# Reordering the first tile pair of a hybrid decoder step: running sums, block turns, a fold wait and a small norm

**Profile.** How to read it: one execution, slowest core, us unless ns; L and a number is a source line. 1 busy time by engine, 2 the same in 40 slices (tenths; PEclk the granted TensorE clock), 3 DMA queues, 4 the chain that set the end, 5 groups by cost and what they waited for, 6 DMA issues and landing times.

```text
span 714.7 us, 12654 instructions; the slowest of 8 cores (708.9 to 714.7 us)
## 1 busy us (share of the span) xinstructions
PE 679.7 (95%) x3726; PEld 327.9 (46%) x3726; DVE 488.1 (68%) x834; ACT 351.8 (49%) x821; POOL 216.2 (30%) x414
## 2 busy tenths in 40 slices
PE   6779799889999999999999999999999999999996
PEld 5544344545554454444444444444444444444442
DVE  4586656588885346798878477877776367888624
ACT  4472534577774123877633333766631145666421
POOL 2072100477773000455421000454420001443300
PEclk9999999999999999999999999999999999999999
DMA  8899962699779577999998552999996334960002
GB/s 200 209 153 173 202 132 50 116 156 160 132 121 164 113 194 157 172 191 194 181 150 148 191 150 43 196 164 163 152 149 108 118 104 81 160 117 0 4 30 88
DMA packets 40469, 98.01 MB, mean 137 GB/s; under 512 B 17086, under 2 KB 17470, under 8 KB 40402
## 3 DMA queue, kind: packets, MB, share of 16 engines
q0 software_dynamic: 18288, 66.59, 58.1%
q1 hardware_dynamic: 21970, 30.35, 14.2%
q10 hardware_dynamic: 144, 0.26, 0.1%
HBM read 150.36 MB, written 10.01 MB: 224 GB/s over the span
## 4 chain that ended last, share of the span: by engine, by line
PE 84%; DMA 8%; DVE 4%; issue 2%; ACT 2%; POOL 0%; DVEq 0%; SPq 0%; ACTq 0%; POOLq 0%
PE G L611 52%; PE G L944 13%; PE G L945 13%; DMA w_down_sb<-w_str 2%; DMA wslot<-w_str 2%; PE TR L611 2%; PE G L1182 1%; DMA x1b<-xp 1%; DMA w_down_sb<-xp 1%; DMA aT<-hbuf 1%; PE TR L567 1%; DVE w_down_sb L806 1%; PE G L898 1%; PE G L899 1%; ACT hbuf L496 0%
## 5 line engine op out<-in xcount | busy, mean ns | idle before, releaser
L1009 ACT ACTIVATE arena<-G,cst_sb 128x512 f32<-128x512 f32 x176 | 135.2, 774 | 75.6 <-PE G L611 75.2
L611 PE MATMUL G<-aT,wslot 128*128 128x512 bf16 x736 | 164.8, 381 | 1.3 <-DVE arena L1047 0.8
L1038 DVE SCALAR_TENSOR_TENSOR arena<-G,cst_sb,arena 128x512 f32<-128x512 f32 x176 | 124.0, 747 | 42.5 <-ACT Esave L1014 37.9
L611 PE MATMUL G<-aT,sm_arena 128*128 128x512 bf16 x672 | 146.8, 379 | 0.3 <-issue 0.2
L1047 DVE SCALAR_TENSOR_TENSOR arena<-G,cst_sb,arena 128x512 f32<-128x512 f32 x176 | 125.5, 744 | 4.9 <-DVE OFp L1045 0.5
L944 PE MATMUL G<-w_down_sb,actT 128*128 128x512 bf16 x330 | 125.1, 379 | 0.0
L945 PE MATMUL G<-w_down_sb,actT 128*128 128x512 bf16 x330 | 125.1, 379 | 0.0
L1018 POOL TENSOR_TENSOR actT<-arena 128x512 bf16<-128x512 f32 x88 | 95.5, 1085 | 82.2 <-ACT arena L1016 64.9
L611 PEld LDWEIGHTS G<-aT,wslot 128*128 128x128 bf16 x736 | 71.0, 98 | 84.8 <-issue 4.2
L611 PEld LDWEIGHTS G<-aT,sm_arena 128*128 128x128 bf16 x672 | 65.5, 98 | 79.3 <-issue 1.2
L496 ACT ACTIVATE hbuf<-x1b 128x1024 bf16<-128x1024 f32 x29 | 30.7, 1057 | 132.9 <-DVE x1b L907 110.6
(11 more groups left out here) (175 smaller groups left out, 763.9 us busy)
## 6 DMA issues: line engine op xcount, KB each, us to landing
wslot<-w_str POOLq DMA_DIRECT2D x58, 512.0 KB, 7.3
sm_arena<-w_str POOLq DMA_DIRECT2D x50, 512.0 KB, 7.5
x1b<-xp SPq DMA_DIRECT2D x13, 512.0 KB, 4.6
yp<-x1b SPq DMA_DIRECT2D x12, 512.0 KB, 3.0
w_down_sb<-w_down POOLq DMA_DIRECT2D x11, 512.0 KB, 9.1
xrot<-xp SPq DMA_DIRECT2D x10, 512.0 KB, 6.5
w_down_sb<-w_str POOLq DMA_DIRECT2D x4, 512.0 KB, 20.3
w_out_sb<-w_out POOLq DMA_DIRECT2D x4, 512.0 KB, 16.8
```

Of the source, the lines that this page charges most:

```text
L611: ins = e.matmul(out_ap, lhsT=wslot[slot][:, k, half * 128:(half + 1) * 128], rhs=rhsT[:, k, c0:c0 + ncols], start=(k == 0), stop=(k == nk ...
L1009: P.op("act", lambda e, tp=tp, g=g, c=c, h=h: e.activation(out=tp[:, h, 2:514], in_=G[g][:, :], func=AF.Identity, scale=cc(C_FW + 3 * c), ...
L1038: P.op("dve", lambda e, g=g, c=c, h=h: e.scalar_tensor_tensor(out=tp[:, h, 1:513], in0=G[g][:, :], scalar=cc(C_FW + 3 * c + 1), in1=tp[:, ...
```

**Starting point.**

| | before |
|---|---|
| time, median of 3 runs | 716.99 us (716.89 to 717.26) |
| profiled execution: time | 716.27 us |
| profiled execution: span of the slowest core (core 5) | 714.7 us |
| spans of the 8 cores | 708.9 to 714.7 us |
| TensorE matmul busy | 679.7 us (95%) |
| VectorE busy | 488.1 us (68%) |
| ScalarE busy | 351.8 us (49%) |
| GpSimd busy | 216.2 us (30%) |
| core 5, 160 to 230 us: TensorE busy | 70.0 of 70 us |
| core 5, 230 to 400 us: TensorE busy | 169.8 of 170 us |
| core 5, 400 to 715 us: TensorE busy | 308.2 of 315 us |

**Computes.**

```python
# head group A: trailing means over 2/4/8/16 positions of u (cumulative sums), minus the token
a = einsum('btgc,gcd->btgd', pooled_mean(u) - u, w_pool) * pool_scale
# head group B: short gated convolution
b = gb * causal_dwconv3(gc * v, conv_w)
x = x + concat(a, b) @ w_out                       # out projection, 1024 -> 1024
h = rmsnorm(x); up = causal_dwconv3(h @ w_up) + bias   # 2 x 2816
x = x + (silu(gate) * val) @ w_down
y = rmsnorm(x)                                     # after the last layer
```

**Change tried.** For tile 1 (`T`), the adds and the mean of a running sum no longer run at the end of a pair's post-processing; `flush` is called by hand. Group 3 runs after `fold(3)`, group 2 after `fold(0)`, group 1 before tile 0's fourth out projection block, group 0 at the place where it was. The first out projection block of tile 0 is given to TensorE in two parts, the last two of its eight row groups (7 and 0) apart, so that only the second part asks for `w_out` group 0. Tile 0's stage 2 norms scale on VectorE and no longer on ScalarE. The last two blocks of tile 1's first norm are turned together, behind the matmuls of one pair. The small columns of pair 1 get a main PSUM bank, tile 0's group 3 mean comes after pair 1 and not before it, and in stage 3 the small columns' scale and turn stand between the two halves of slot 1, before the activations of that slot.

```diff
-        U_AT = ({3: (2.5, 1, 4), 2: (3, 2, 5), 1: (5, 4, 8), 0: (7, 7, 8)}, {3: (1,), 2: (2,), 1: (4,), 0: (8,)},
+        U_AT = ({3: (2.5, 1, 4), 2: (3, 2, 5), 1: (5, 4, 8), 0: (7, 7, 8)}, {3: (3,), 2: (2,), 1: (1,), 0: (0,)},
                 {3: (0,), 2: (1,), 1: (4,), 0: (7,)})
...
-                gsm = self.smalls(slot, pi in (2, 3)) if small else None
+                gsm = self.smalls(slot, pi in (1, 2, 3)) if small else None
...
-                self.flush(pi)
                 if s != 1:
+                    self.flush(pi)
                     self.run_late()
...
             return norm_transpose(x1[r], 128, [("x1", r)], hb, hk, aT, i * 128, C_G2, [("aT", k, i) for k in range(8)],
-                                  act_scale=(s == 0), dma=(s >= 1 and i < 3))
+                                  dma=(s >= 1 and i < 3))
 
         def s2_block(s, i):
             gab = (galloc(), galloc())
-            s2_mm(s, i, S2_KORDER, True, True, gab)
+            if (s, i) == (0, 0):
+                s2_mm(s, i, S2_KORDER[:6], True, False, gab)
+                s2_mm(s, i, S2_KORDER[6:], False, True, gab)
+            else:
+                s2_mm(s, i, S2_KORDER, True, True, gab)
             return s2_post(s, i, gab)
...
                 for half in range(2):
                     mm_feat(slot, half, aT, akeys, TW, G[gs[half]][:, :], gs[half])
+                    if small and j == 1 and half == 0:
+                        hook(1)
                 if small and j == 1:
                     rest = post(j, gs, None)
-                    hook(1)
                     small_A(0, small_mm(slot0))
...
         nt[1].step()
+        S.pair(ws[1], False)
         S.flush(2.5)
-        S.pair(ws[1], False)
...
         S_pair()
-        nt[2].step()
-        S.mid = nt[3].step
+        S.mid = lambda: (nt[2].step(), nt[3].step())
         S_pair()
...
         fold(3)
         S.flush(8)
+        T.flush(3)
         fold(2)
...
         fold(0)
+        T.flush(2)
         n2 = [s2_block(0, 0)]
...
         n2[1].step()
+        T.flush(1)
         n2.append(s2_block(0, 3))
...
         gab_s = s2_small_mm(n2[3].step)
-        T.flush(8)
+        T.flush(0)
```

**Effect.** Change in run time: -0.66%.

The changed kernel takes 712.61 us where the kernel before takes 717.2 (medians, 20 runs of each side by side): ratio 0.9934, 95% interval 0.992 to 0.9948, that is 3.7 to 5.7 us less.

The account below looks back on a forecast made before the run. TensorE was taken to set the end from 62 us. Gains of 6.8 us and up to 1.11 us, less 2.4 us for VectorE's load, gave minus 5.5 us: 711.5 us, between 707.5 and 715.5.

Parts of the forecast that it names:

- tile 1's running sums taken out of the way of two evictions: TensorE, 74 to 91 us: adds moved behind VectorE's evictions remove stalls of 1.49 and 1.97 us and 1.53 us of lower clock.
- the 6.8 us: Gain expected between 74 and 91 us on TensorE: stalls of 1.49, 1.97 and 1.80 us plus 1.53 us of slowed matmuls.
- the clock term of 1.53 us: After the two VectorE stalls, eight matmuls take 3.42 us instead of 1.89 at granted clock 0.57; 1.53 us to be gained.
- The fold wait of 1.80 us: TensorE's stall for the fold's last copy, 1.80 us; the split block's first twelve matmuls, about 2.6 us, should cover it.
- The scales on VectorE, counted as a cost: Tile 0's scales load VectorE among the out projections, where TensorE already waits 0.75 us twice; part of 2.4 us off.
- The small norm's 1.11 us: Stage 3: the small norm's turn inside slot 1 removes up to 1.11 us of TensorE stall.
- The 2.4 us taken off for VectorE's load: Gain that may return as longer waits, from scales and two sums among the out projections and at stage 3's start.
- The moves before the folds, counted as zero: Before 62 us, where TensorE waits for weights from DMA: block turns and tile 0's group 3 mean bring zero.
- The feared way to the other side, 719 us: Group 3's sums delay banks for tile 1's fourth pair; TensorE waits 4 us longer, clock falls, 719 us; slower given 0.08.

**Why the time came out near the forecast, and for other reasons.**

The forecast was 711.5 us, 5.5 less; measured were 712.61, 4.6 less by the medians. The size was right and the main term of its sum was wrong. That the total came near is luck: 5.0 us were booked for moving the running sums, which brought nothing, while the scales, booked as a cost, brought 1.9 us, and the split brought more than was counted.

- **What made the kernel faster.** Two parts, the split of the first out projection (2.95 us) and the norm scales on VectorE (1.87), and a third of 1.22 us, the small norm inside a slot. With the split alone undone the kernel took 0.9970 of the time before in place of 0.9934; with the scales alone put back on ScalarE 0.9964; with the running sums alone put back 0.9921, as fast as with them moved. From the first fold matmul to stage 3 TensorE needed 46.58 us before and 42.38 after (mean of 8 cores); 45.33 without the split, 44.25 without the scales, 42.57 without the moved sums. Some of that is clock: from the folds to stage 3 the granted clock is 1.00 on all eight cores of the changed kernel, while without the split a wait of 3.66 us left six cores at the lower clock for a time, and without the scales a wait of 2.14 us left four.
- **The step that failed: tile 1's running sums taken out of the way of two evictions should have given 1.49 + 1.97 us of stalls and 1.53 us of lower clock, 5.0 of the 6.8 us.** The stalls did vanish. But VectorE had the sums still to do, and in the changed kernel they moved on to other waits: 1.30 us before the first out projection, and 0.40 and 1.40 us before turns of tile 0's norm. With the sums alone put back, the stretch up to the out projections grew by 2.35 us (10.28 to 12.63) and the out projections shrank by 2.16 (32.10 to 29.94). Moved alone, in the kernel before, the sums gained nothing either (ratio 0.9997, 0.9968 to 1.0027), but in another way: the wait for the fold's last copy grew from 1.80 to 3.66 us, and after it the clock fell to its lower level on seven of the eight cores, so that the out projections took 33.93 us where they had taken 31.80. On the one core that kept the upper clock they took 31.91. The forecast followed the work to the place that it left and not to the place where it arrived.
- **Also in that step: the clock term of 1.53 us was read from one core.** Eight matmuls of tile 1's fourth pair, or the eight before them, took 3.1 to 3.5 us instead of 1.89 on three of the eight cores (3 and 5 after the stall of 1.97 us, 2 after a first stall of 2.80); on the others 1.89 after stalls of 1.97 to 2.06. Those three needed 15.7 to 16.1 us from the folds to the out projections, the others 13.7 to 14.5. The core that the page shows was one of the three. Over all eight cores these matmuls lost about 0.5 us, an estimate: 1.21, 1.60 and 1.53 us on three cores, shared among eight.
- **The fold wait of 1.80 us: right mechanism, mis-sized in both directions.** The split did hide the wait for the last copy, but the first part then waited 1.30 us for ScalarE's copies of the fold of group 1. Ahead of these stands ScalarE's copy of `u` for tile 1's group 1, which writes the buffer that group 3 used, so it waited 3.50 us for the moved group 3 sums. When those sums came 0.29 us sooner, the out projection came 0.29 us sooner; that the whole 1.30 us hangs on them was not tried. Without the split, that delay made the wait 3.66 us; so the split was worth 2.95 us with the sums moved (2.14, together with the moves before the folds, with sums and scales at their old places), where 1.80 was counted.
- **The scales on VectorE, counted as a cost, were a gain of 1.87 us** with the sums at either place (44.25 against 42.38 and 44.44 against 42.57); with the sums moved, 0.8 of it was lower clock on half of the cores. The scale of a block takes 752 ns on VectorE and 1132 on ScalarE, and on ScalarE it stood behind the squares of the next block (1.06 us and two short instructions). With the sums inside the pairs the scales on VectorE take away both turn waits of 0.75 us; with the sums moved, waits of 2.14 and 0.76 us become 0.40 and 1.40. The Trainium skill (VectorE: DVE Perf Modes, "The perf-mode tier table") has a `tensor_scalar` on fp32 in SBUF in the 2x mode and a `tensor_tensor` in the 1x mode. The trace agrees: 752 ns for the scale of 1024 columns, 690 ns for an add of 512.
- **The small norm's 1.11 us: right.** From stage 3's first matmul to its first small column matmul the mean fell by 1.22 us, and by the same amount in every kernel that had this part. How much of it reaches the end was not tried alone.
- **The 2.4 us taken off for VectorE's load were the right kind of thing, too small and too vaguely placed:** the moved sums cost 2.16 us among the out projections, and the 1.30 us before the first of them besides, while the scales, counted in the same 2.4, cost nothing. In stage 3 the mean stretch from the first small column matmul to the end grew by 0.85 us in the profiled pair, but over the kernels of the experiments it lay between 583.5 and 585.5 us in no order that follows an edit; whether some of the gain is lost there stays open.
- **The moves before the folds, counted as zero, were zero in the profiled pair:** the first fold matmul starts at 73.03 and 73.05 us. They were not run alone.
- **The feared way to the other side, 719 us, did not come.** Tile 1's fourth pair was to wait 4 us for banks and to fall to the lower clock; it runs without a gap. Both things did appear one place later where the first out projection was left in one piece: a wait of 3.66 us, for ScalarE's copies and not for banks, and after it the lower clock, on six cores with everything else changed and on seven with the sums moved alone.

**What to carry to other kernels.**

Work moved off a stall on an in-order engine is gained only if it lands where that engine has slack on every chain that passes it: look up what the engine releases at the new place before the stall is booked as a gain, and see who waits for the buffer that the moved work now holds longer. Splitting an accumulation so that only its last part asks for the operand that comes last is cheap, and it is worth more the later that operand comes. Read a stall, and above all a clock loss, from all cores before it goes into a sum, and ask of a wait that grows whether the clock falls behind it: with the sums moved alone that cost about as much as the growth of the wait itself.

**What the runs showed of the hardware that was not expected.**

The two cores of a pair (0 and 1, 2 and 3, and so on) run the same program on the same amount of data, but one of them ends later: in 19 executions of the changed kernel the spans of a pair differed by more than 2 us in 69 of 76 cases, by 4.2 us in the median, and which core is late changes from run to run. In the profiled one the late cores 0, 3, 4 and 7 waited 3.5, 4.0, 3.3 and 2.5 us for one weight slot near 147 us, their partners at most 1.3 us there, and part of their matmuls then ran at the lower clock (granted clock 0.76 to 0.88 from 146 to 160 us, 1.00 on the partners). The Trainium skill (HBM Reference, "Specifications (TRN2)") says that two cores share the bandwidth of a domain; whether that is what makes one core of a pair late, no run here shows: none took the partner away, and from 146 to 160 us the late cores moved as much (159 to 166 GB/s) as their partners (151 to 157). The metric is the slowest core, so it always takes the late ones.

The same idle time did not always cost the clock: after a stall of 1.97 us TensorE's next eight matmuls took 3.49 us on core 3 and 1.89 us on core 4 of the kernel before. With the sums moved alone, the same wait of 3.66 us was followed by a clock of 0.50 to 0.58 (from 88 to 92 us) on seven cores and by 1.00 on core 4.
